# The last level of a triangular inverse in two halves of the heads, first and second products issued in turn

## The edit

The last level is done for heads 0 to 3 and 4 to 7 apart. The list holds three groups in place of two: the first products of heads 0 to 3; then the first products of heads 4 to 7 issued in turn with the second products of heads 0 to 3; then the second products of heads 4 to 7. A first product contracts over rows 0 to 63 and writes partitions 64 to 127, a second product contracts over rows 64 to 127 and writes partitions 0 to 63. Each half has its own bank and its own copy by ScalarE. With one group more in each of ten passes of the loop, the list has 92 groups instead of 82, over which the attention items are spread.

```diff
--- before.py
+++ after.py
@@ -909,7 +909,8 @@
         half = lambda what: [(what, t, a) for a in range(2)] if now and t else []
         delta += [one("turn_x") + both("vt", now, t) + both("kt", now, t) + both("at", t == LAST, t),
                   both("KS", before >= 1, before) + both("QS", before == LAST, LAST), half("Y5"), both("VN", before >= 0, before),
-                  one("Z") + half("ZT"), both("SKV", 0 <= before < LAST, before), one("Y6"), one("W6")]
+                  one("Z") + half("ZT"), both("SKV", 0 <= before < LAST, before), half("Y6")[:1], half("Y6")[1:] + half("W6")[:1],
+                  half("W6")[1:]]
     S = range(len(spans(T)))
     head = [[("row",), ("q_norm",)]] + [[("vtr", f, g)] for f in range(KA) for g in range(3)]
     head += [[("qT",)]] + [[("ksq", f)] + [("ksum", f, s) for s in S] for f in range(KA)]
@@ -1021,7 +1022,7 @@
 
         def left(eng, t):
 
-            wait_filled(eng, ("Y6", t) if t else ("kt", 0, 1))
+            wait_filled(eng, ("Y6", t, 1) if t else ("kt", 0, 1))
             eng.wait_ge(x_turned, t + 1)
 
         def walk(steps):
@@ -1116,7 +1117,8 @@
                     for h in range(H):
                         nc.gpsimd.tensor_tensor(band[:, h], hidden[:, NEAR:T], band[:, h], ALU.add).then_inc(near_ready, 1)
 
-            walk({"kt": lambda t, g: zero_blocks(t) if (t, g) == (0, 1) else None, "W6": zero_blocks, "band": near_keys})
+            walk({"kt": lambda t, g: zero_blocks(t) if (t, g) == (0, 1) else None, "W6": lambda t, g: zero_blocks(t) if g == 1 else None,
+                  "band": near_keys})
 
         @block.tensor
         def _(pe):
@@ -1164,19 +1166,46 @@
                     if what == "Z":
                         pe.wait_ge(x_turned, t + 1)
                         read(pe, ("Y5", t, 0))
-                    elif what == "Y6":
+                    for h in range(H):
+                        c5 = slice(BLK * h, BLK * h + BLK)
+                        last = nc.tensor.matmul(out[second_of(0), c5], W[second_of(0), s, h, second_of(0)],
+                                                Y5[second_of(0), s, h], start=True, stop=True)
+                    last.then_inc(filled, 1)
+
+                def first_product(t, h, out):
+                    c = slice(HALF * (h % 4), HALF * (h % 4) + HALF)
+                    return nc.tensor.matmul(out[down, c], U[up, t % RING, h, down], X[up, t % RING, h, up],
+                                            start=True, stop=True)
+
+                def second_product(t, h, out):
+                    c = slice(HALF * (h % 4), HALF * (h % 4) + HALF)
+                    return nc.tensor.matmul(out[up, c], Y6[down, t % RING, h], W[down, t % RING, h, down],
+                                            start=True, stop=True)
+
+                def first_products(t, g):
+
+                    if g == 0:
                         read(pe, ("Z", t))
-                    elif what == "W6":
-                        read(pe, ("ZT", t, 1))
-                        read(pe, ("Y6", t))
-                    for h in range(H):
-                        c, c5 = slice(HALF * h, HALF * h + HALF), slice(BLK * h, BLK * h + BLK)
-                        to, w, x = {
-                            "Z": lambda: (out[second_of(0), c5], W[second_of(0), s, h, second_of(0)], Y5[second_of(0), s, h]),
-                            "Y6": lambda: (out[down, c], U[up, s, h, down], X[up, s, h, up]),
-                            "W6": lambda: (out[up, c], Y6[down, s, h], W[down, s, h, down])}[what]()
-                        last = nc.tensor.matmul(to, w, x, start=True, stop=True)
-                    last.then_inc(filled, 1)
+                        out = job("Y6", t, 0)
+                        for h in group(0):
+                            last = first_product(t, h, out)
+                        last.then_inc(filled, 1)
+                        return
+                    firsts, seconds = job("Y6", t, 1), job("W6", t, 0)
+                    read(pe, ("ZT", t, 1))
+                    read(pe, ("Y6", t, 0))
+                    for i in range(4):
+                        first, second = first_product(t, 4 + i, firsts), second_product(t, i, seconds)
+                    first.then_inc(filled, 1)
+                    second.then_inc(filled, 1)
+
+                def second_products(t, g):
+                    if g:
+                        out = job("W6", t, 1)
+                        read(pe, ("Y6", t, 1))
+                        for h in group(1):
+                            last = second_product(t, h, out)
+                        last.then_inc(filled, 1)
 
                 def both_halves(t, a):
 
@@ -1199,7 +1228,7 @@
                                 last = nc.tensor.matmul(outs[i][a, c5], Y5[b, s, h], W[b, s, h, b], start=True, stop=True)
                             if h == H - 1:
                                 last.then_inc(filled, 1)
-                return both_halves if what in ("Y5", "ZT") else products
+                return {"Z": products, "Y6": first_products, "W6": second_products}.get(what, both_halves)
 
             def keys_by_state(t, g):
                 pe.wait_ge(s_kept, step_no(t - 1, g))
@@ -1209,7 +1238,7 @@
 
             def solve(t, g):
                 if t:
-                    read(pe, ("W6", t))
+                    read(pe, ("W6", t, g))
                     pe.wait_ge(rhs_made, step_no(t - 1, g))
                 else:
                     pe.wait_ge(x_turned, 1)
@@ -1527,15 +1556,15 @@
                     last = nc.scalar.activation(vnew[:, h], slot(h), ACT.Copy, scale=out_weight[:, t, h:h + 1])
                 last.then_inc(v_new, 1)
 
-            def keep_y6(t):
-                wait_filled(act, ("Y6", t))
-                nc.scalar.activation(Y6[HALF:P, t % RING].rearrange("p h c -> p (h c)"), bank_of(("Y6", t))[HALF:P],
-                                     ACT.Copy).then_inc(read_act, 1)
-
-            def keep_w6(t):
-                wait_filled(act, ("W6", t))
-                nc.scalar.activation(W[0:HALF, t % RING, :, HALF:P],
-                                     bank_of(("W6", t))[0:HALF].rearrange("p (h c) -> p h c", h=H), ACT.Copy,
+            def keep_y6(t, g):
+                wait_filled(act, ("Y6", t, g))
+                nc.scalar.activation(Y6[HALF:P, t % RING, 4 * g:4 * g + 4].rearrange("p h c -> p (h c)"),
+                                     bank_of(("Y6", t, g))[HALF:P, 0:4 * HALF], ACT.Copy).then_inc(read_act, 1)
+
+            def keep_w6(t, g):
+                wait_filled(act, ("W6", t, g))
+                nc.scalar.activation(W[0:HALF, t % RING, 4 * g:4 * g + 4, HALF:P],
+                                     bank_of(("W6", t, g))[0:HALF, 0:4 * HALF].rearrange("p (h c) -> p h c", h=4), ACT.Copy,
                                      scale=-1.0).then_inc(read_act, 1)
 
             def weigh_queries(t, g):
```

## The program it belongs to

```python
def gated_delta_rule(q, k, v, g, beta):
    ...
    A = jnp.where(strict, jnp.einsum('bhnid,bhnjd->bhnij', kb, k) * L, 0.0)
    eye = jnp.eye(CHUNK, dtype=A.dtype)
    Tm = lax.linalg.triangular_solve(eye + A, jnp.broadcast_to(eye, A.shape),
                                     left_side=True, lower=True, unit_diagonal=True)
    u = jnp.einsum('bhnij,bhnje->bhnie', Tm, v * beta[..., None])
    w = jnp.einsum('bhnij,bhnjd->bhnid', Tm, kb * jnp.exp(gc)[..., None])
    ...
    def step(S, xs):
        u_n, w_n, qd_n, kd_n, att_n, gl_n = xs
        v_new = u_n - jnp.einsum('bhcd,bhde->bhce', w_n, S)
        o = jnp.einsum('bhcd,bhde->bhce', qd_n, S) + jnp.einsum('bhij,bhje->bhie', att_n, v_new)
        S = S * gl_n[..., None, None] + jnp.einsum('bhcd,bhce->bhde', kd_n, v_new)
        return S, o
```

## Where the time went without the edit

| | before |
|---|---|
| median of 3 runs (us) | 706.19 |
| profiled execution, slowest core (us) | 706.78 |
| its span (us) | 704.9 |
| span of the eight cores (us) | 687.3 to 704.9 |
| TensorE busy over the span | 629.6 us, 89% |
| VectorE busy | 457.4 us, 65% |
| ScalarE busy | 289.8 us, 41% |
| granted TensorE clock of this core, mean | 0.961 |

### One profiled run, no edit

How to read it: one execution, slowest core, us unless ns; L and a number is a source line. 1 busy time by engine, 2 the same in 40 slices (tenths; PEclk the granted TensorE clock), 3 DMA queues, 4 the chain that set the end, 5 groups by cost and what they waited for, 6 DMA issues and landing times. The chain is left out here.

```text
span 704.9 us, 11537 instructions; the slowest of 8 cores (687.3 to 704.9 us)
## 1 busy us (share of the span) xinstructions
PE 629.6 (89%) x4613; PEld 569.7 (81%) x4613; DVE 457.4 (65%) x805; ACT 289.8 (41%) x558; POOL 136.9 (19%) x103
## 2 busy tenths in 40 slices
PE   2568997999899999999999999954878999999987
PEld 1458896999899999999999999953756778888633
DVE  2930665588887749998999999302727774757510
ACT  5634524655545562111243233103455576464500
POOL 0341022121222222332243226010000300000000
PEclk9999998999999999999999999985889998999999
DMA  8926079346526665764444536117781331375740
GB/s 212 242 35 96 13 169 273 115 135 185 166 63 189 184 195 161 160 196 141 131 131 164 148 135 188 65 54 213 224 206 55 108 94 40 99 218 195 268 150 30
DMA packets 138856, 103.06 MB, mean 146 GB/s; under 512 B 38316, under 2 KB 127260, under 8 KB 138732
## 3 DMA queue, kind: packets, MB, share of 16 engines
q1 hardware_dynamic: 121540, 82.04, 42.6%
q10 hardware_dynamic: 17264, 20.29, 8.5%
HBM read 80.04 MB, written 22.00 MB: 145 GB/s over the span
## 5 line engine op out<-in xcount | busy, mean ns | idle before, releaser
L75 PE MATMUL pj<-h_high,w_high 128*128 128x352 f32 (+3 forms) x600 | 197.3, 329 | 5.0 <-PEq L125 5.0
L76 PE MATMUL pj<-h_low,w_high 128*128 128x352 f32 (+3 forms) x600 | 194.0, 323 | 0.0
L77 PE MATMUL pj<-h_high,w_low 128*128 128x352 f32 (+3 forms) x600 | 193.8, 323 | 0.0
L75 PEld LDWEIGHTS pj<-h_high,w_high 128*128 128x128 f32 (+1 forms) x600 | 113.2, 189 | 5.9 <-issue 5.4
L76 PEld LDWEIGHTS pj<-h_low,w_high 128*128 128x128 f32 (+1 forms) x600 | 113.0, 188 | 0.5
L77 PEld LDWEIGHTS pj<-h_high,w_low 128*128 128x128 f32 (+1 forms) x600 | 112.9, 188 | 0.2
L637 ACT ACTIVATE raw<-pj 128x352 f32<-128x352 f32 (+1 forms) x72 | 31.1, 464 | 132.8 <-PE pj L77 131.6
L790 DVE SCALAR_TENSOR_TENSOR y<-raw,cw,y 128x1040 f32<-128x1040 f32 x48 | 79.1, 1647 | 1.7
L493 POOL TENSOR_TENSOR w_low<-w_raw,w_high 128x1024 fp32r<-128x1024 f32 x24 | 65.1, 2714 | 2.0
L84 PE MATMUL pj<-own_raw,h_own 128*128 128x256 f32 x256 | 60.5, 391 | 5.1 <-DMA own_raw<-in_w_in 5.1
L491 POOL CAST w_high<-w_raw 128x1024 fp32r<-128x1024 f32 x24 | 28.8, 1199 | 161.8 <-PE pj L77 150.3
(11 more groups left out here) (234 smaller groups left out, 1029.7 us busy)
## 6 DMA issues: line engine op xcount, KB each, us to landing
own_raw<-in_w_in SPq DMA_DIRECT2D x22, 1024.0 KB, 7.3
w_raw<-in_w_in SPq DMA_DIRECT2D x24, 512.0 KB, 6.1
y_dram<-y ACTq DMA_DIRECT2D x16, 576.0 KB, 3.0
arena<-grow_dram SPq DMA_DIRECT2D x8, 576.0 KB, 7.4
U_dram<-arena ACTq DMA_DIRECT2D x8, 576.0 KB, 4.8
yv<-y_dram SPq DMA_DIRECT2D x9, 512.0 KB, 5.1
yk<-y_dram SPq DMA_DIRECT2D x9, 512.0 KB, 6.3
U_t<-U_dram SPq DMA_DIRECT2D x8, 512.0 KB, 6.8
```

The costliest lines, as they stand in the source:

```text
L75: nc.tensor.matmul(out, w_high, x_high, start=(k == 0), stop=False)
L76: nc.tensor.matmul(out, w_high, x_low, start=False, stop=False)
L77: last = nc.tensor.matmul(out, w_low, x_high, start=False, stop=(k == len(ws) - 1))
```

## Expected

TensorE's instruction stream was taken to set the pace in the scan. From 706.2 us, 3.9 us were taken off for alternation and 1.2 us added for hand-overs, with moved attention work at zero: 703.5 us, range 700.5 to 707.5.

## Timing with the edit

Run time went up by 1.7%.

The change takes 717.75 us (median; 717.01 to 718.11) against 705.99 us for the kernel before on the same chip: ratio 1.0173, 95% interval 1.0153 to 1.0193. It is slower by 1.7%, where 703.5 us was predicted.

A forecast was written before the change was run, and what follows sets the result against it.

The forecast's parts named there:

- TensorE's stream sets the pace in the scan: Scan, about 500 to 656 us: TensorE busy 144.45 of 156 us; shortening its stream or waits shortens the kernel.
- Alternating passes in two quarters of the array: Middle run of each scan step: 64x64 passes every 31 instead of 61 ns, saving about 0.48 us, 3.9 in eight steps.
- Two open hand-overs: ScalarE's copy between first and second products: twice about 0.55 us instead of 0.77 in four open places, 1.2 us back.
- The attention work is spread over more places: Attention work between the scan's runs: its spread over more places was counted as zero.
- The way named to the slower side: Scan: 64x64 passes overlap little, gain some 1 us; both hand-overs open in most steps, 0.55 us more in eight: 709.6 us.

## Review

### Why the prediction was wrong

The main cause of the measured outcome is where the attention work stands between the steps of the scan. The diff splits one group of the list, the list grows from 82 to 92 groups, and the attention items, which are spread evenly over the groups, move to other gaps. With the kernel before and an empty group put in, all products and copies untouched, the kernel took 715.25 us against 707.5. With the change whole and only the items of steps 1 to 4 back behind their old groups, it took 709.19 us in place of 717.75; with all of them back, 710.87 us. Those two are 0.3% over the kernel before.

The places cost more with the halved level than without. Take the stretch from the first solve of the scan to the last, as a median over the eight cores: the new places add 5.5 us to the kernel before (156.7 to 162.2), and 12.4 us to the change (156.4 with the old places, 168.8 with the new). The new places alone make less than half of the loss in the stretch, the halves in the old places none of it; together they make all of it.

The prediction, point by point:

- TensorE's stream sets the pace in the scan, and what shortens its work or its waits shortens the kernel: right. With the change's items in their old places and its last second products put behind the next step's transposes, TensorE worked 4.2 us less with the same idle time, and the stretch was 3.9 us shorter. Most of the change's loss came in by the waits.
- Alternating passes in two quarters of the array would halve the pitch from 61 to 31 ns and save 3.9 us in eight steps: right in mechanism and size. In the change, core 2, the sixteen passes of a mixed run begin between 626.04 and 626.51 us, 0.47 / 15 = 31 ns apart. The kernel of the point above, whose stretch came out 3.9 us shorter, took 705.45 us, ratio 0.9964. Without the alternation the change took 723.79 us, with 4.2 us more of work for TensorE. The Trainium skill, "TensorEngine Tiling (Array Packing)", section Key Properties, says that different tiles of the array can load weights and multiply in parallel; the trace agrees, at this pitch. (Eight times 0.48 us is 3.84 and not 3.9, and four times 1.10 - 0.77 us is 1.3 and not 1.2. Neither matters for the miss.)
- Two open hand-overs (first products, ScalarE's copy, second products, with nothing between) of 0.55 us in place of one of 0.77, in four places, 1.2 us in all: the price of one was right, the number was too small. The copy of half the columns was taken as 350 ns and took 378. In the last step of the change, core 2, the two hand-overs stood open for 0.56 and 0.46 us. With the attention items in their old places and nothing between the last two runs, hand-overs stood open thirteen times for 6.5 us together, against 2.7 us before, and the whole idle time rose by 3.4 us. This term alone would have made the forecast about 2 us too low (3.4 against 1.2), "no change" instead of a small gain.
- "The attention work is spread over more places, which I count as zero": this is the step that failed. It cost 12.4 us in the stretch (156.4 with the old places, 168.8 with the new) between two kernels whose products and copies are the same. The size is that of the halved level; with the level whole the same term was 5.5 us, and not zero either.

The rows for the second and third point, TensorE on core 2 of the change (start us, us, what, [idle before]); L1177 are first products, L1182 second ones, L1561 the copy of the first products by ScalarE:

```profile
...
626.04 0.27 PE L1177 MATMUL br<-X_t,U_t 64*64 64x64 f32 x1
626.05 0.27 PE L1182 MATMUL br<-W_t,Y 64*64 64x64 f32 x1
...
626.50 0.22 PE L1177 MATMUL br<-X_t,U_t 64*64 64x64 f32 x1
626.51 0.22 PE L1182 MATMUL br<-W_t,Y 64*64 64x64 f32 x1
...
662.48 0.29 PE L1177 MATMUL br<-X_t,U_t 64*64 64x64 f32 x2 [0.56 <-ACT Y L1561]
...
663.74 0.65 PE L1182 MATMUL br<-W_t,Y 64*64 64x64 f32 x8 [0.46 <-ACT Y L1561]
...
```

How the places cost that much can be read in the second step of the scan, core 5 of the change. The timeline (start us, us, engine, what, [idle before]):

```profile
...
534.15 2.18 ACT L1556 ACTIVATE vnew<-scan,out_weight 128x128 f32<-128x128 f32 x8 [1.17 <-PE scan L1248]
...
536.34 1.28 ACT L1617 ACT_TABLE_LOAD   x1
537.63 3.95 ACT L1617 ACTIVATE operands<-operands 128x1040 f32<-128x1040 f32 x4
...
538.74 4.94 DVE L1472 SCALAR_TENSOR_TENSOR operands<-operands,nw 128x1040 f32<-128x1040 f32 x4 [1.77 <-ACT operands L1617]
538.81 0.68 PE L1177 MATMUL br<-X_t,U_t 64*64 64x64 f32 x8
541.61 0.38 ACT L1561 ACTIVATE Y<-br 64x256 f32<-64x256 f32 x1
542.13 0.24 PE L1177 MATMUL br<-X_t,U_t 64*64 64x64 f32 x1 [2.65 <-ACT Y L1561]
...
543.71 2.16 DVE L1412 SCALAR_TENSOR_TENSOR S<-S,whole,scan 128x128 f32<-128x128 f32 x8
545.78 1.28 DVE L1477 COPY operands<-br 128x512 f32<-128x512 f32 x2
546.52 1.11 PE L1182 MATMUL br<-W_t,Y 64*64 64x64 f32 x8 [2.39 <-DVE operands L1477]
...
```

The first products are done near 539.5 us, but ScalarE is in the middle of the norm of the attention's keys, a table load and four calls of 1,040 columns, and makes the 0.38 us copy only at 541.61: TensorE idles 2.65 us. The scaling of the keys holds VectorE for 4.94 us, so the state update and a copy of the attention's bias band are late too, and the second products wait 2.39 us for the bank that this copy sets free. Here halves and places meet: a bank is taken again five results later, and the halved level takes four banks where it took two. In the list of the change the second products therefore wait for the bank of the first band product; in the list of before, and in that with the empty group, the result five back is older.

In the kernel before, core 5, the same norm stood ahead of ScalarE's copy of the solve (L1527), cost one wait of 2.32 us in the state update behind it, and kept clear of the last level:

```profile
...
531.23 3.95 ACT L1588 ACTIVATE operands<-operands 128x1040 f32<-128x1040 f32 x4
...
535.09 2.15 ACT L1527 ACTIVATE vnew<-scan,out_weight 128x128 f32<-128x128 f32 x8
536.35 3.65 PE L1226 MATMUL scan<-vnew,kd 128*128 128x128 f32 x16 [2.32 <-ACT vnew L1527]
...
```

The Trainium skill, "ScalarE: Activation LUTs", section What ACT_TABLE_LOAD costs, gives about 1,283 ns for such a load; the trace agrees, 1.28 us. The same section adds a drain of about 1,380 ns to each switch, and there the trace differs: the load begins 0.01 us after the call before it ends (534.15 + 2.18 us), and the next call begins 0.01 us after the load, so the switch cost 1.28 us here and not twice that.

At the end of the seventh step the attention's gate moved from ahead of the next block's first group to behind it, where VectorE has another 2.16 us of work queued. After, core 2, VectorE:

```profile
...
647.73 2.16 DVE L1419 SCALAR_TENSOR_TENSOR at<-br,inv_k,own_decay 128x128 f32<-128x128 f32 x8 [0.92 <-PE br L1151]
...
650.03 0.69 DVE L1506 TENSOR_TENSOR gate<-gate,inv 128x512 f32<-128x512 f32 x1
...
```

and TensorE, which needs the gate:

```profile
...
650.87 0.63 PE L1341 MATMUL br<-consts,gate 128*128 128x128 f32 x4 [2.28 <-DVE gate L1506]
...
```

Waits make up 10.0 of the 12.1 us (idle time 11.2 to 21.2). The rest is busy time, and it goes with the clock: TensorE has 3.8 us less to do with alternation (busy time 145.4 before, 141.6 in the change with the old places), yet was busy 148.3 us in the change, at a granted clock of 0.92 on average instead of 0.96. Full speed is 2.4 GHz, and the lower level is 1.2 GHz: before, core 5, 20 matmuls of attention values took 2.59 us at 581.7 us, at a granted clock of 0.50, and 20 of the same form 1.46 us at 607.4 us, at 1.00. That the lower clock follows from the idle time was not tested apart from it, and the two move together only roughly: the kernel without alternation was idle for 18.5 us at a clock of 0.91, the change for 21.2 us at 0.92. The clock is also low where TensorE hardly waits. Before, core 5, it was busy 19.84 of the 20 us from 580 us, at a granted clock of 0.83:

```profile
...
580.00:600.00 20.00, 19.84 (x229) 17.96 (x230) 9.95 (x31) 12.31 (x34) 0.17 (x1) 0.83 0.23 62
...
```

The range, 700.5 to 707.5 us, had no room for this, as the term was taken as zero and not as unknown. The way named to the slower side, 709.6 us, went by little overlap of the passes and by open hand-overs of 0.55 us. The overlap came in full, and the waits were up to five times as long, so it was too low for the same reason.

### What to carry to other kernels

Where one list sets the order of work for several engines and its filler work is spread by a formula over the number of groups, adding a group is a change of the whole schedule. Before pricing such a diff, print the order of both lists and look for long items of ScalarE or VectorE that now stand ahead of a short copy that TensorE waits for; or hold the filler in place and move it as a change of its own. A hand-over with nothing between costs half a microsecond here, one behind another branch's long work up to five times that. The two changes can also need each other: here the new places cost 5.5 us in the stretch with the level whole and 12.4 us with it halved, so moving the filler by itself shows only part of what it will do.

### What the runs showed of the hardware that was not expected

In one comparison waiting was charged twice. Against the change with the attention items in their old places (idle 14.6 us, clock 0.96, busy 141.6 us), the change has 6.6 us more of idle time and pays 6.7 us more in busy time for the same products: about another microsecond at the lower clock with each one of waiting. It is no rule, as short waits were not charged so. The change with the items in the old places has 3.4 us more of idle time than the same kernel with the last second products later (14.6 and 11.2 us), all of it in waits of at most 0.6 us, and only 0.4 us more of busy time (141.6 and 141.2 us), at the same clock of 0.96. What sets the two cases apart, the length of the waits (up to 2.7 us in the change) or their place, was not tested.
